# Gate and up block products summed in open PSUM sums, with partial sums copied by ScalarE

### What does this kernel compute?

```python
def swiglu(x, w_gate, w_up, w_down):          # x (1032, 1024), D_FF = 2816
    return (jax.nn.silu(x @ w_gate) * (x @ w_up)) @ w_down

x = x + 0.5 * swiglu(rmsnorm(x, ffn1_norm), ffn1_w_gate, ffn1_w_up, ffn1_w_down)
...
x = x + 0.5 * swiglu(rmsnorm(x, ffn2_norm), ffn2_w_gate, ffn2_w_up, ffn2_w_down)
```

### Which lines change?

The seven products now land in three pairs of banks instead of four. p1 opens a sum in a main bank pair, and p6, p7 and p4 add to it (no start flag); p2 has a pair of its own; p5 opens a sum to which p3 adds. The running sum is read between the additions: ScalarE copies it after p1, after p6 (p1+p6) and p5 from its own pair, straight into the result tiles; VectorE adds p2, the main sum after p7, and the sum p5+p3 to these copies (three joins instead of seven), and takes the fourth corner c21 from the main bank after p4 with the scaling in the same instruction. TensorE therefore waits in front of p6, p7, p3 for the three copies and in front of p4 for the join of c22; the main bank alternates between two pairs from group to group. The hooks (work between the joins) keep their order, but those named p2, p6 and p5 now all run between the joins of c11 and c22.

The three copies stand in ScalarE's program at n = 0, 2, 3 of a group; the piece at n = 2 ends with the other work of that place (`extra`, which in the first block is `prepare` for group 1, and the Silu of odd groups), and the copy of p5 stands behind it. In group 19 the hidden tiles' high parts come after all of the group.

```diff
+READS = ("c11", "c22", "c12", "c21")
 def read_number(q, name):
-    return 6 * q + ORDER.index(name)
+    return 4 * q + READS.index(name) + 1
...
+        def main_bank(q):
+            return twos[3 if q % 2 else 0]
...
# TensorE, group(f, q)
+                first, second, third = main_bank(q), twos[1], twos[2]
+                to = {"p1": first, "p2": second, "p6": first, "p5": third, "p7": first, "p3": third, "p4": first}
                 for n, name in enumerate(ORDER):
                     o = 7 * q + n
-                    out = twos[o % 4]
-                    if o >= 4:
-                        before, m = divmod(o - 4, 7)
-                        if m == 0:
-                            pe.wait_ge(*f.copied.past(before + 1))
+                    out = to[name]
+                    opens = name in ("p1", "p2", "p5")
+                    if name == "p1" and q >= 2:
+                        pe.wait_ge(*f.ev.past(read_number(q - 2, "c21")))
...
+                    if name == "p6":
+                        pe.wait_ge(*f.copied.past(3 * q + 1))
...
+                    if name == "p7":
+                        pe.wait_ge(*f.copied.past(3 * q + 2))
+                    if name == "p3":
+                        pe.wait_ge(*f.copied.past(3 * q + 3))
+                    if name == "p4":
+                        pe.wait_ge(*f.ev.past(read_number(q, "c22")))
...
-                                                start=(k == 0 and i == 0), stop=(k == 3 and i == 2))
+                                                start=(opens and k == 0 and i == 0), stop=(k == 3 and i == 2),
+                                                skip_group_check=not opens)
...
# ScalarE
-            def part(f, q):
-
-                act.wait_ge(*f.done.past(7 * q + 1))
-                if q:
-                    act.wait_ge(*f.ev.past(6 * q - 1))
-                act.activation(halved(f.p[:]), twos[7 * q % 4], ACT.Copy).then_inc(f.copied.sem, 1)
+            def part(f, q, name):
+                first, second = result_tiles(f, q)
+                bank, to = {"p1": (main_bank(q), first[:, 0:HT]), "p6": (main_bank(q), first[:, HT:T]),
+                            "p5": (twos[2], second[:, HT:T])}[name]
+                if name == "p1":
+                    if q % 2:
+                        act.wait_ge(*f.h_stored.past(32 * (q // 2 + 1)))
+                    elif q:
+                        act.wait_ge(*f.h_ready.past(q // 2))
+                act.wait_ge(*f.done.past(number(q, name) + 1))
+                act.activation(halved(to), bank, ACT.Copy).then_inc(f.copied.sem, 1)
...
             def group(f, q, extra=None):
-                part(f, q)
                 for n in range(7):
+                    if n in (0, 2, 3):
+                        part(f, q, ORDER[n])
                     if 7 * q + n + RING < NOPS:
                         operand_high(f, 7 * q + n + RING)
                     if n == 2:
                         if q == 0:
                             first_silu(f)
                         if extra:
                             extra()
                         if q % 2:
...
# VectorE, corners(f, q, between): the seven joins become
+                join(first[:, 0:HT], twos[1], 1, "p2")
+                hook("p2", "p6", "p5")
+                join(second[:, HT:T], main_bank(q), 3, "p7")
+                hook("p7")
+                join(first[:, HT:T], twos[2], 2, "p3")
+                hook("p3")
...
# VectorE, last_corner(f, q)
+                dve.wait_ge(*f.done.past(number(q, "p4") + 1))
+                dve.tensor_tensor(halved(second[:, 0:HT]), main_bank(q), halved(rstd[:, 0:HT]), ALU.mult).then_inc(f.ev.sem, 1)
...
+                dve.tensor_tensor(second[:, HT:T], second[:, HT:T], rstd[:, HT:T], ALU.mult).then_inc(f.scaled.sem, 1)
```

More of the change, by code:

```diff
@@ L226, in build, with result_tiles @@
         twos = [banks[:, n:n + 2, 0:QT] for n in (0, 2, 4, 6)]
+        def main_bank(q):
+            return twos[3 if q % 2 else 0]
+        def result_tiles(f, q):
+            return f.u if q % 2 else f.g[(q // 2 + 1) % 2]
         def whole(name):
@@ L249, in ffn_tiles @@
             f.s = [at(f"w_sum{tag}_{n}", sums, [512], skip=512 * n) for n in range(3)]
-            f.p = at(f"part{tag}", sums, [HT], skip=3 * 512)
             f.stage = [at(f"stage{tag}_{n}", tile, [T]) for n, tile in enumerate(stage + raw + gate[1])]
@@ L355, in build @@
         f1.done, f2.done = counted("products", 7 * NG)
-        f1.copied, f2.copied = counted("parts_copied", NG)
-        f1.ev, f2.ev = counted("products_read", 6 * NG)
+        f1.copied, f2.copied = counted("parts_copied", 3 * NG)
+        f1.ev, f2.ev = counted("results_read", 4 * NG)
         f1.scaled, f2.scaled = counted("scaled", NG + 1)
@@ L515, in down @@
                     x_again(f, src, 6)
-                    sp.wait_ge(*f.ev.past(6 * NG))
                     x_again(f, src, 3)
@@ L877, in group @@
                           "p7": mix(2)}
+                first, second, third = main_bank(q), twos[1], twos[2]
+                to = {"p1": first, "p2": second, "p6": first, "p5": third, "p7": first, "p3": third, "p4": first}
                 for n, name in enumerate(ORDER):
                     o = 7 * q + n
-                    out = twos[o % 4]
-                    if o >= 4:
-                        before, m = divmod(o - 4, 7)
-                        if m == 0:
-                            pe.wait_ge(*f.copied.past(before + 1))
-                        else:
[L886 to L890, removed]
+                    out = to[name]
+                    opens = name in ("p1", "p2", "p5")
+                    if name == "p1" and q >= 2:
+                        pe.wait_ge(*f.ev.past(read_number(q - 2, "c21")))
+                    if name == "p2":
+                        if q:
+                            pe.wait_ge(*f.ev.past(read_number(q - 1, "c11")))
+                        else:
+                            pe.wait_ge(*f.rooted.past(3))
+                            if f.tag == "2":
+                                pe.wait_ge(*f.taken.past(4))
+                    if name == "p6":
+                        pe.wait_ge(*f.copied.past(3 * q + 1))
+                    if name == "p5":
+                        if q:
+                            pe.wait_ge(*f.ev.past(read_number(q - 1, "c12")))
+                        else:
+                            pe.wait_ge(*f.taken.past(4))
+                    if name == "p7":
[4 more added lines that the diff above has]
+                        pe.wait_ge(*f.ev.past(read_number(q, "c22")))
                     if o in (number(0, "p6"), number(0, "p7")):
@@ L909, in ffn @@
                         if b == 0 and m < 2:
-                            pe.wait_ge(*f.ev.past(read_number(NG - 1, "p7" if (f.tag, m) == ("2", 0) else "p3")))
+                            pe.wait_ge(*f.ev.past(read_number(NG - 1, "c12" if AT["d" + f.tag, 0, m][0] else "c11")))
                         products(("d" + f.tag, b, m), f.hh[first:first + n], f.hl[first:first + n],
@@ L1287, in hidden_high @@
                     act.wait_ge(*f.op_ready.past(NOPS))
-                    act.wait_ge(*f.ev.past(6 * NG))
+                    act.wait_ge(*f.ev.past(4 * NG))
                     act.wait_ge(*f.h_ready.past(NG // 2 + 1))
@@ L1712, in corners @@
             def corners(f, q, between):
[L1713 to L1720, removed]
-                    dve.drain()
[L1722 to L1740, removed]
@@ L1742, in last_corner, with join, hook @@
-            def last_corner(f, q, finish):
-                dst = f.u if q % 2 else f.g[(q // 2 + 1) % 2]
-                finish()
+                first, second = result_tiles(f, q)
+                def join(tile, bank, copy, name):
+                    dve.wait_ge(*f.copied.past(3 * q + copy))
+                    dve.wait_ge(*f.done.past(number(q, name) + 1))
+                    dve.tensor_tensor(halved(tile), bank, halved(tile), ALU.add).then_inc(f.ev.sem, 1)
+                def hook(*names):
+                    for name in names:
+                        if between.get(name):
+                            between[name]()
@@ new lines, in corners, with last_corner @@
+                join(first[:, 0:HT], twos[1], 1, "p2")
[4 more added lines that the diff above has]
+                hook("p3")
+                if q < NG - 1:
+                    dve.drain()
+                    scale(first)
+            def last_corner(f, q):
+                first, second = result_tiles(f, q)
+                dve.wait_ge(*f.done.past(number(q, "p4") + 1))
+                dve.tensor_tensor(halved(second[:, 0:HT]), main_bank(q), halved(rstd[:, 0:HT]), ALU.mult).then_inc(f.ev.sem, 1)
@@ L1747, in last_corner @@
                         hidden_low(f, j)
-                    scale(dst[0])
+                    dve.drain()
+                    scale(first)
                 dve.drain()
-                scale(dst[1]).then_inc(f.scaled.sem, 1)
```

(7 more changed lines are left out.)

### What did one profiled run look like?

The page is one execution under the profiler, slowest core; times in us unless marked ns, Lnnn a source line. Parts: engine busy times, 40 slices in busy tenths (PEclk is TensorE's granted clock), DMA queues, the critical chain, the costliest instruction groups (busy, mean ns, idle before and its releaser), DMA issues.

```text
span 2136.0 us, 36227 instructions
## 1 busy us (share of the span) xinstructions
PE 2123.2 (99%) x15378; PEld 2092.7 (98%) x15378; DVE 1384.2 (65%) x1277; ACT 741.7 (35%) x1100; POOL 895.8 (42%) x532
## 2 busy tenths in 40 slices
PE   9999999999999999999999999999999999999998
PEld 9999999999999999999999999999999999999998
DVE  7887676682123557878888596786767667741226
ACT  7423223230001224678786540123322322310004
POOL 4554444443333323343534553233644444434440
PEclk9999999999999999999999999999999999999999
DMA  5122122263323322311112332132222212353222
GB/s 171 60 100 80 61 98 80 80 218 110 100 72 96 120 80 82 137 44 42 53 42 80 140 93 80 50 119 80 80 75 86 80 65 95 133 196 99 91 59 80
DMA packets 64753, 197.81 MB, mean 93 GB/s; under 512 B 9416, under 2 KB 18120, under 8 KB 64592
## 3 DMA queue, kind: packets, MB, share of 16 engines
q1 hardware_dynamic: 63440, 194.97, 26.7%
q10 hardware_dynamic: 1152, 0.52, 0.1%
HBM read 149.37 MB, written 46.26 MB: 92 GB/s over the span
## 4 chain that ended last, share of the span: by engine, by line
PE 88%; DVE 5%; DVEq 2%; ACT 2%; issue 1%; DMA 0%; ACTq 0%; SPq 0%; POOL 0%; POOLq 0%
PE banks L794 44%; PE banks L900 36%; PE banks L1172 2%; PE banks L838 2%; DVE mix_lo L1682 0%; PE banks L1083 0%; DVE total L1883 0%; DMA x<-in_xt 0%; ACT gate_a L1436 0%; DVEq L1721 0%; PE banks L1079 0%; PE banks L1061 0%; ACT gate_x L1436 0%; PE banks L1053 0%; DVE decay L2059 0%
## 5 line engine op out<-in xcount | busy, mean ns | idle before, releaser
L665 POOL TENSOR_TENSOR w_lo<-w_raw,w_hi 128x1024 fp32r<-128x1024 f32 (+1 forms) x100 | 269.5, 2695 | 170.3 <-DVE xbc L2030 123.4
L663 POOL TENSOR_SCALAR w_hi<-w_raw 128x1024 fp32r<-128x1024 f32 (+1 forms) x91 | 102.3, 1124 | 563.9 <-PE banks L794 511.1
L794 PE MATMUL banks<-h_hi,w_lo 128*128 128x344 f32 x948 | 303.5, 320 | 0.4 <-DVE up L1722 0.4
L794 PE MATMUL banks<-h_lo,w_hi 128*128 128x344 f32 x948 | 302.9, 319 | 0.0
L794 PE MATMUL banks<-h_hi,w_hi 128*128 128x344 f32 x948 | 302.6, 319 | 0.0
L794 PE MATMUL banks<-u_hi,w_lo 128*128 128x344 f32 x864 | 286.2, 331 | 0.4
L794 PE MATMUL banks<-u_hi,w_hi 128*128 128x344 f32 x864 | 276.4, 320 | 0.0
L794 PE MATMUL banks<-u_lo,w_hi 128*128 128x344 f32 x864 | 276.1, 320 | 0.0
L1796 DVE SCALAR_TENSOR_TENSOR x<-banks,x 128x1032 f32<-128x1032 f32 x42 | 51.8, 1233 | 313.7 <-PE banks L794 313.7
L794 PEld LDWEIGHTS banks<-h_hi,w_lo 128*128 128x128 f32 x948 | 178.0, 188 | 0.6 <-DVE up L1722 0.6
L794 PEld LDWEIGHTS banks<-h_hi,w_hi 128*128 128x128 f32 x948 | 178.3, 188 | 0.0
(11 more groups left out here) (356 smaller groups left out, 5627.9 us busy)
## 6 DMA issues: line engine op xcount, KB each, us to landing
w_raw<-in_gate_up SPq DMA_DIRECT2D x46, 512.0 KB, 4.4
hidden<-up SPq DMA_DIRECT2D x44, 516.0 KB, 3.6
stage<-hidden SPq DMA_DIRECT2D x44, 516.0 KB, 3.8
raw<-in_gate_up SPq DMA_DIRECT2D x40, 512.0 KB, 4.3
w_raw<-in_w_in SPq DMA_DIRECT2D x36, 512.0 KB, 4.3
w_raw<-in_down SPq DMA_DIRECT2D x32, 512.0 KB, 4.6
x<-in_xt SPq DMA_DIRECT2D x16, 516.0 KB, 6.6
x_kept<-x SPq DMA_DIRECT2D x16, 516.0 KB, 5.2
```

What stands on the lines that cost most here:

```text
L663: pool.tensor_scalar(w_hi[s][:, 0:n], w_raw[s][:, 0:n], 1.0, 0.0, ALU.mult, ALU.add)
L665: pool.tensor_tensor(w_lo[s][:, 0:n], w_raw[s][:, 0:n], w_hi[s][:, 0:n].bitcast(F32), ALU.subtract).then_inc(split, 1)
L794: end = pe.matmul(out[:, c, 0:CH], w[s][:, k * P:(k + 1) * P], x[kx][:, c * CH:(c + 1) * CH], start=(first and n == 0), stop=(last and n = ...
```

### How long did it take before?

| What | Before |
|---|---|
| median of three runs | 2135.74 us (2135.51 to 2137.76) |
| the profiled execution: its span | 2136.0 us |
| TensorE (PE) busy | 2123.2 us, 99% |
| VectorE (DVE) busy | 1384.2 us, 65% |
| GpSimd (POOL) busy | 895.8 us, 42% |
| ScalarE (ACT) busy | 741.7 us, 35% |
| mean granted TensorE clock | 0.998 of full speed |
| longest waits of TensorE for another engine | 1.8 us (at the start), 0.8, 0.7, 0.4 us |
| chain that ended last, by line | L794 (down and mixer products) 44%, L900 (the block products) 36% |

### Did it help?

The kernel needs nearly the same time, 0.48% more.

The changed kernel takes 2146.92 us (median of four runs, 2145.86 to 2148.05), the kernel before 2135.88 us beside it (2135.51 to 2137.76). The ratio is 1.0048, 95% interval [1.0034, 1.0063]: about 11 us slower. The two profiled executions lie 8.1 us apart, 2144.1 against 2136.0 us: the one of the kernel before is the slowest of its four (2137.76 us), the one of the changed kernel the fastest (2145.86 us).

What follows compares the result with a forecast made beforehand. The prediction took TensorE to bound the kernel, busy 2123.2 of 2136.0 us. Its terms, 6.4 (group 1) + 0.5 (group 0) + 3.0 (group 19, both blocks), gave about 10 us more: 2145 us, range 2139 to 2150.

Steps and rivals of the forecast that it cites:

- TensorE bounds the kernel: Whole kernel: TensorE is busy 2123.2 of 2136.0 us and keeps every matmul, so taking four of seven VectorE joins buys nothing.
- A steady group opens no gap: Steady groups: p1 copies lie 20.16 us apart; each 0.60 us copy has one 2.88 us product's time, and Silu fits.
- In group 1 of the first block the copy of p5 stands behind an exponential: Group 1, first block: copy of p5 ends about 99.4 us, p3 would have begun at 93.0, so it waits about 6.4 us.
- the forecast's 99.4 us for the copy: Group 1, first block: copy of p5 would end at 100.1 us, less about 0.7 us for one VectorE join less ahead.
- In group 0 the first Silu costs 0.5 us net: Group 0: the copy of p5 stands behind the first Silu, costing some 0.5 us net.
- In group 19 of each block p4 waits 1.5 us: Group 19, both blocks: late high parts put c22 at 459.5 to 461.5 where p4 was due at 459.0; about 1.5 us, twice.
- the forecast's own upper price of 2.9 us each: Group 19: VectorE makes three low parts before joining c22, priced at 1.2 to 2.9 us each.
- The strongest way to the other side: VectorE finishes weight sums and small exponential several us sooner, stalls shrink to 1 or 2 us: 2136 us, within 0.2%, chance 0.15.

### Why was the prediction right?

The forecast was 2145 us (2139 to 2150), slower; measured were 2146.92 us against 2135.88 us. **The main cause of the slowdown is order, not work**: ScalarE and VectorE run their programs in order, and the change put copies and a join that TensorE now waits for behind unrelated work in a few groups. With that work moved out of their way in all four places (on ScalarE in groups 0, 1 and 19, on VectorE in group 1), and the change otherwise as it is, the kernel took 2135.35 us against 2137.36 us for the kernel before beside it. The forecast added up 9.9 us; the traces differ by 8.1 us and the medians by 11.0 us. That the total came so close is in part luck, as the terms show.

- *TensorE bounds the kernel and its matmuls do not change, so work taken off VectorE buys nothing.* Right. VectorE's busy time fell from 1384.2 to 1292.0 us. With every gap removed the time is that of before, ratio 0.9994 [0.9985, 1.0003].
- *A steady group opens no gap.* Right. In the second block the way from group 0 to group 19 took 383.39 us, before 383.32 us.
- *In group 1 of the first block the copy of p5 stands behind an exponential that waits for VectorE, a table load and Silu, and p3 waits 6.4 us.* The place and the cause were right; the size was not. The wait is 4.6 us: the exponential ran at 93.25 us, where the forecast's 99.4 us for the copy put it at about 95.3. The forecast took one join less off VectorE's time; in fact its sums for the next weights also began earlier, at 87.06 us instead of 88.99, because the GpSimd operation that they wait for ended at 86.92 us instead of 88.85. What the forecast did not have is the clock: after 4.6 us without work TensorE ran p3 at the 1.2 GHz level and took 4.49 us for it instead of 2.88. 4.6 + 1.6 = 6.2 us, close to 6.4 by two errors that cancel: that is luck. With table load and Silu alone moved behind the copy, the gap was 1.3 us, the clock stayed at 1.00, and the kernel took 2139.67 us in one run.
- *In group 0 the first Silu costs 0.5 us net.* Of this size on average, but not in every execution. In the trace of the changed kernel TensorE did not wait there, nor in one other with the same group 0; in three more it waited 1.1, 1.1 and 1.7 us. In those three one VectorE operation ahead of that Silu began while a GpSimd operation was running and took 1.1 us longer; in the two others it began before GpSimd did (last section). Against the wait stand 0.8 us that the kernel before lost in group 1.
- *In group 19 of each block p4 waits 1.5 us, because three low parts of hidden tiles stand ahead of the join of c22 and their high parts now come late.* The mechanism was right, the wait is 0.9 us each; the way from group 19 to the first residual grew by 0.9 and 1.1 us. The three low parts took 4.37 us together. By the forecast's own upper price of 2.9 us each the join would have come at about 464 us (453.8 + 1.0 + 3 x 2.9 + 0.7), not at 461.5, so the upper end of that term was added up wrongly. With the high parts made right behind the copy of p1, both waits vanished and the kernel took 2143.79 us.
- *The strongest way to the other side, VectorE so much sooner that the stalls shrink to 1 or 2 us,* went the right way and not far enough: the exponential ran 2.7 us sooner than before, 2 us sooner than forecast, and the wait was 1.8 us shorter than forecast.

One thing the forecast did not see: a place can be blocked twice. With ScalarE's preparation in group 1 alone moved behind the copy of p5 the kernel still took 2142.82 us, since p4 of the same group then waited 1.7 us for a join behind VectorE's half of that preparation.

### What carries over to other kernels?

When a result is read out of PSUM between two additions instead of after the last, its copy gets a deadline of one product (2.88 us here), and the place of that copy in its engine's program counts more than the engine's load (ScalarE is 36% busy). Walk through the groups that are not like the others (the first, the last, those with extra work hooked in) and ask for each new wait what stands ahead of its releaser and what that in turn waits for. Then do it again for the next wait in line, because moving one blocker shows the one behind it.

### What did the runs show of the hardware?

- TensorE's granted clock stayed at 1.00 during gaps of 4.6 and 4.7 us in the midst of dense work and fell to 0.50 within 0.6 us of the work after them; it stayed at 1.00 after gaps of 1.1 to 1.7 us. At the lower level p3 lost 1.6 us, a third of what the gap itself cost.
- The same level comes and goes in the mixer, which the change does not touch. All seven traces have there a wait of 0.3 us and then 2 us of matmuls of eight columns. Behind them four (the kernel before and the changed kernel among them) run at 0.50 for 3.4 us, and three do not. The views of windows, for the kernel before and for the kernel with all places cleared:

```profile
787.10:790.40 3.30, 3.30 (x14) 0.50 0.54 195
...
786.20:789.50 3.30, 3.30 (x23) 1.00 0.50 177
```

  From the first to the last of the mixer's twelve convolution inputs it is 135.3 to 135.4 us in the four traces and 133.8 us in the three. Of 18 runs of the kernel before, the eight with a mean granted clock of 0.999 took 2135.4 to 2136.3 us and the ten with 0.998 took 2137.1 to 2137.7 us. So 1.5 us or a little more of a run's time is this stretch; what decides whether the clock falls there stays open. Both profiled executions of the result have it, and like for like the change cost 8.1 us; the median of the kernel before rests on runs of 2135.5 to 2136.0 us, which, by their time, are without it. What the three slower runs of the changed kernel lost on top was not shown.
- Small VectorE operations that began while a GpSimd operation was running ended only when that one had ended. Of 105 operations of 128x8 in the preparations before 140 us, in seven traces, the 30 that began during a GpSimd operation took 0.6 to 1.3 us, and each ended 0.02 to 0.03 us after it; the other 75 took 0.16 to 0.20 us. In group 0 a low part of 1032 columns that began at 59.47 us, ahead of GpSimd's start at 59.56 us, took 1.23 us in the changed kernel; where it began at 59.58 us, behind GpSimd's start at 59.51 us (with ScalarE's preparation of group 1 moved alone), it took 2.32 us, 1.1 us of them after GpSimd's operation had ended, and p3 of group 0 then waited. The traces show the coincidence every time; no run takes GpSimd's work alone away.
